# Mixture-of-experts routing in a hybrid decoder step: rows gathered by token lists in place of a scatter

**Trace summary.** The page is one execution under the profiler, slowest core; times in us unless marked ns, Lnnn a source line. Parts: engine busy times, 40 slices in busy tenths (PEclk is TensorE's granted clock), DMA queues, the critical chain, the costliest instruction groups (busy, mean ns, idle before and its releaser), DMA issues.

```text
span 1169.4 us, 25492 instructions
## 1 busy us (share of the span) xinstructions
PE 1032.6 (88%) x10314; PEld 682.5 (58%) x10314; DVE 524.2 (45%) x1352; ACT 310.6 (27%) x843; POOL 94.1 (8%) x115
## 2 busy tenths in 40 slices
PE   7999996499988399999899989989999936999985
PEld 3686454366654267777788877456655524666632
DVE  2580338122222745497545553766623461222218
ACT  0102003122323023323334332155420132322220
POOL 0010002100000300000211110311000030000011
PEclk9999997699999599999899997899999967999997
DMA  9558106999995831122322242565351099999945
GB/s 348 237 182 163 32 1 251 347 362 375 377 391 222 270 133 52 69 83 77 89 79 74 73 140 77 174 258 197 135 200 36 1 370 322 384 374 374 407 151 195
DMA packets 82845, 236.19 MB, mean 202 GB/s; under 512 B 9488, under 2 KB 50496, under 8 KB 64160
## 3 DMA queue, kind: packets, MB, share of 16 engines
q1 hardware_dynamic: 64304, 153.15, 36.3%
q0 software_dynamic: 11248, 56.14, 13.8%
q10 hardware_dynamic: 7168, 25.17, 6.5%
HBM read 201.44 MB, written 51.87 MB: 217 GB/s over the span
## 4 chain that ended last, share of the span: by engine, by line
PE 82%; DVE 7%; DMA 5%; issue 4%; POOL 1%; ACT 1%; POOLq 0%; DVEq 0%; SPq 0%; ACTq 0%
PE bank L1245 15%; PE bank L1159 9%; PE bank L1420 9%; PE bank L1269 8%; PE bank L1336 5%; PE bank L1517 4%; PE bank L1355 3%; PE bank L1227 2%; PE bank L1392 2%; DMA ring<-in_stream_dram 1%; PE bank L1770 1%; PE bank L1795 1%; DMA xrows<-x,rowi 1%; PE bank L1497 1%; PE bank L1534 1%
## 5 line engine op out<-in xcount | busy, mean ns | idle before, releaser
L1159 PE MATMUL bank<-ring,cat 128*128 128x512 f32 x256 | 112.6, 594 | 1.3 <-ACT cat L1947 1.3
L1420 PE MATMUL bank<-xT,ring 128*128 128x288 f32 x448 | 110.9, 407 | 0.0
L1420 PEld LDWEIGHTS bank<-xT,ring 128*128 128x128 f32 x448 | 84.6, 190 | 23.8 <-issue 1.1
L1245 PE MATMUL bank<-ring,work 128*32 128x128 f32 (+1 forms) x1536 | 91.7, 313 | 1.8 <-issue 1.7
L2387 DVE TENSOR_TENSOR work<-work,bank 128x192 f32<-128x192 f32 x32 | 11.3, 355 | 164.8 <-ACT work L1915 164.8
L1159 PEld LDWEIGHTS bank<-ring,cat 128*128 128x128 f32 x256 | 47.5, 190 | 57.2 <-issue 57.2
L1245 PEld LDWEIGHTS bank<-ring,work 128*32 128x32 f32 (+1 forms) x1536 | 64.5, 120 | 27.3 <-issue 12.8
L2394 DVE COPY work<-bank 64x512 f32<-64x512 f32 x64 | 44.0, 688 | 67.9 <-PE bank L1269 67.5
L1336 PE MATMUL bank<-xT,ring 128*128 128x288 f32 x256 | 63.1, 407 | 0.0
L1227 PE MATMUL bank<-const,work 96*128 96x96 f32 x256 | 30.5, 268 | 33.4 <-DMA work<-xrows 33.4
L1227 PEld LDWEIGHTS bank<-const,work 96*128 96x128 f32 x256 | 24.5, 151 | 55.5 <-DMA work<-xrows 33.9
(11 more groups left out here) (438 smaller groups left out, 1863.5 us busy)
## 6 DMA issues: line engine op xcount, KB each, us to landing
ring<-in_stream_dram SPq DMA_DIRECT2D x71, 1024.0 KB, 12.2
cat<-in_stream_dram SPq DMA_DIRECT2D x16, 1024.0 KB, 15.7
xT<-in_stream_dram SPq DMA_DIRECT2D x16, 1024.0 KB, 16.9
work<-in_stream_dram SPq DMA_DIRECT2D x16, 1024.0 KB, 17.1
by_batch<-in_pages_dram SPq DMA_DIRECT2D x128, 128.0 KB, 2.4
work<-xrows ACTq DMA_DIRECT2D x32, 384.0 KB, 8.4
yrows<-work ACTq DMA_DIRECT2D x32, 384.0 KB, 10.7
xrows<-work POOLq DMA_DIRECT2D x1, 6144.0 KB, 40.5
```

Of the source, the lines that this page charges most:

```text
L1159: i = pe.matmul(bank(n)[0:ROWS[tile], :], cat[:, k, tok(tile)], slot(w[k // 4], 4, 512)[:, k % 4, :], start=(k == 0), stop=(k == KC - 1))
L1245: i = pe.matmul(by_half[rows * q:rows * q + rows, :, to:to + width], xgT[:, e % 2, k, at:at + rows], w[:, :, width * q:width * q + width], ...
L1420: i = pe.matmul(bank(n + s)[:, 0:nn], slot(w, KC, 256)[:, k, P * (m % 2):P * (m % 2) + P], xT[:, k, a:a + nn], start=(k == 0), stop=(k == ...
```

**Starting point.**

| | us |
|---|---|
| median of 3 runs | 1169.12 (1168.68 to 1170.28) |
| the profiled execution's own time | 1171.21 |
| its span in the trace | 1169.4 |
| PE busy | 1032.6 (88%) |
| DVE busy | 524.2 (45%) |
| ACT busy | 310.6 (27%) |
| POOL busy | 94.1 (8%) |
| DMA moved | 236.19 MB, mean 202 GB/s |

**Reference program.**

```python
score  = sigmoid(x @ w_router)                  # (T, 16), one router for both layers
biased = score + bias
group  = best of 4 groups of 4 experts, by the sum of its two largest biased scores
e1, e2 = the two largest biased scores inside that group
gate_k = score[e_k] / (score[e1] + score[e2])
y      = sum_k gate_k * (silu(x @ w_gate[e_k]) * (x @ w_up[e_k])) @ w_down[e_k]
x      = layernorm(ALPHA * x + y)
```

**Modification.** One batch of five tiles is routed after tile 4 is normed. Sums, a scan and products on the lists give, for every expert, the token number that stands at each of its 96 places: `onehot[token, j, place]` times `named[token, j, expert]`, ten products on PE (`token_lists`), copied to the integer array `idx`. POOL keeps a copy of the normed rows in DRAM (`xkept`, one plain DMA for a tile as soon as it is normed), and gathers each expert's rows from it by `idx`, experts 0 to 3 at once and expert e + 4 when expert e's rows have been transposed. A place without a token has index 0 and receives row 0. `xrows`, its clearing, the scatters and ACT's loads are gone. The row numbers for the final gather, and the gates, are worked out after `idx`. `ln_params(1)` and `ln_params(3)` are issued after the first four gathers.

```diff
-FRONT = [..., ("o", 4), ("mT", 3), ("pos", 0), ("rt", 3),
-         ("mT", 4), ("rt", 4), ("pos", 1)]
+FRONT = [..., ("o", 4), ("mT", 3), ("rt", 3),
+         ("mT", 4), ("rt", 4), ("pos", 0), ("list", 0)]
...
# SP
-                        sp.wait_ge(scattered[layer], 32 * NT)
                         for i in range(2):
                             sp.wait_ge(xg_loaded[layer][i], 16)
...
# POOL, pool_mixture
-                pool.wait_ge(rows_cleared, 16)
-                pool.wait_ge(early_rows, layer + 1)
+                def gather_rows(e):
+                    pool.indirect_dma_start(
+                        out=xg[0:CAP, e % NXG, :], out_offset=None, in_=xkept,
+                        in_offset=bass.IndirectOffsetOnAxis(ap=idx[0:CAP, e:e + 1], axis=0))\
+                        .then_inc(xg_loaded[layer][e % NXG], 16)
                 for tile in range(NT):
-                    if tile == BATCHES[1][0]:
-                        pool.wait_ge(rows_ready, layer + 1)
-                    for k in range(2):
-                        pool.indirect_dma_start(out=xrows, ...).then_inc(scattered[layer], 16)
+                    pool.wait_ge(ln_done, 2 * layer * NT + tile + 1)
+                    pool.dma_start(xkept[tok(tile), :], x[0:ROWS[tile], tile, :]).then_inc(x_kept, 16)
+                landed(pool, job(f"{layer}.list0"), 1)
+                pool.wait_ge(x_kept, 16 * NT * (layer + 1))
+                for e in range(NXG):
+                    gather_rows(e)
+                ln_params(2 * layer + 1)
                 flag = is_crowded(pool, layer)
...
                 with pool.Else():
+                    for e in range(NXG, N_EXP):
+                        take(pool, ejob(layer, e - NXG, "T1"))
+                        gather_rows(e)
+                    pool.wait_ge(rows_named, layer + 1)
...
-            pool.dma_start(xrows[0:N_EXP * CAP]..., zero[0:CAP]...).then_inc(rows_cleared, 16)
-            pool.wait_ge(ln_done, NT)
-            ln_params(1)
...
# PE
+                def token_lists():
+                    n = job(f"{L}list0")
+                    claim(pe, n)
+                    for k in range(2):
+                        pe.wait_ge(slots_found, 2 * layer + k + 1)
+                        for j in range(NT * k, NT * k + NT):
+                            i = pe.matmul(bank(n)[0:CAP, 0:N_EXP], onehot[:, j, :], named[:, j, :],
+                                          start=(j == 0), stop=(j == 2 * NT - 1))
+                    done(i, n)
...
# ACT
-                    act.wait_ge(scattered[layer], 32 * NT)
-                    for e in range(NXG):
-                        load_rows(e)
...
-                            if e + NXG < N_EXP:
-                                take(act, ejob(layer, e, "T1"))
-                                load_rows(e + NXG)
...
# DVE, assign
+                step(dve.tensor_tensor_scan(flat_e(running), c("within"), flat_e(by_expert), 0.0, ALU.mult, ALU.add))
+                step(dve.tensor_tensor(based, pair, running.rearrange("p e j -> p j e"), ALU.mult))
+                step(dve.tensor_reduce(rank, based, AX.X, ALU.add))
+                for k in range(2):
+                    dve.tensor_tensor(named[:, NT * k:NT * k + NT, :], pair[:, NT * k:NT * k + NT, :], token, ALU.mult)
                 take(dve, n)
+                step(dve.tensor_tensor(based, pair, bank(n)[:, 0:N_EXP]..., ALU.mult))
+                step(dve.tensor_reduce(place, based, AX.X, ALU.add))
+                step(dve.tensor_tensor(place, place, rank, ALU.add))
+                for k in range(2):
+                    of = slice(NT * k, NT * k + NT)
+                    dve.tensor_tensor(onehot[:, of, :], c("slots")..., place[:, of]..., ALU.is_equal).then_inc(slots_found, 1)
+                give(dve.tensor_reduce(s1[:, 0:1], bank(n)[:, N_EXP:2 * N_EXP], AX.X, ALU.max), n)
...
+                n = job(f"{layer}.list0")
+                take(dve, n)
+                give(dve.tensor_copy(idx[0:CAP, :], bank(n)[0:CAP, 0:N_EXP]), n)
...
# DVE, mixture
-                route(layer, 0)
-                step(dve.memset(score[NS:P, NT - 1, :], 0.5))
                 norm_output(layer, 4)
-                assign(layer, 0)
-                route(layer, 1)
-                assign(layer, 1)
+                route(layer)
+                assign(layer)
```

More of the change, by code:

```diff
@@ L81, in constant_table @@
     put("ones", np.ones((P, P)))
-    put("rowbase", np.tile(CAP * np.arange(N_EXP) * 1.0, (P, 1)))
+    put("rowbase", np.tile(CAP * np.arange(N_EXP) - 1.0, (P, 1)))
+    put("token", i + P * np.arange(NT)[None, :] * 1.0)
+    put("slots", np.tile(np.arange(CAP) + 1.0, (P, 1)))
+    put("within", np.tile(np.arange(2 * NT) > 0, (P, N_EXP)))
     i = np.arange(P)[:, None] % CH
@@ L725, in program @@
             o += NT * N_EXP
-        nobody = view(work, o, N_EXP)
-        o += N_EXP
-        score, biased, t0, t1, sel, gates, logit, both = g_
-        both_at = o - (NT + 1) * N_EXP
-        earlier = view(work, o, 3, N_EXP)
-        o += 3 * N_EXP
+        score, biased, t0, _, _, gates, logit, both = g_
+        by_expert = view(work, 4608 + 3 * NT * N_EXP, N_EXP, 2 * NT)
+        pair = by_expert.rearrange("p e j -> p j e")
+        sel, t1 = pair[:, 0:NT], pair[:, NT:2 * NT]
         gs, gt, gm = (view(work, o + NT * NG * i, NT, NG) for i in range(3))
@@ L735, in program @@
         s2 = view(work, o + NT, NT)
-        row = view(work, o + 2 * NT, NT, 2)
+        row = view(work, o + 2 * NT, 2, NT)
         gate2 = view(work, o + 4 * NT, NT, 2)
@@ L739, in program @@
         total = view(work, o + 6 * NT, N_EXP)
-        o += 6 * NT + N_EXP
+        rank = view(work, o + 6 * NT + N_EXP, 2 * NT)
+        place = view(work, o + 8 * NT + N_EXP, 2 * NT)
+        o += 10 * NT + N_EXP
         assert o <= 5600, o
@@ L748, in program @@
         yS = view(work, o, NYS, D_MODEL)
+        onehot = view(work, o, 2 * NT, CAP)
+        named = view(work, o + 2 * NT * CAP, 2 * NT, N_EXP)
+        running = view(work, o + 2 * NT * (CAP + N_EXP), N_EXP, 2 * NT)
+        based = view(work, o + 2 * NT * (CAP + 2 * N_EXP), 2 * NT, N_EXP)
         o += NYS * D_MODEL
@@ L2283, in route @@
+                step(dve.tensor_tensor(gt, sum2[:, :, :, 0], sum2[:, :, :, 1], ALU.max))
+                step(dve.tensor_tensor(gs, gs, gt, ALU.max))
+                first_of(gm, gt, gs, s1, NG, ALU.not_equal)
+                for t in range(NT):
                     one = lambda v: v[:, t].rearrange("p (g e) -> p g e", g=NG)
```

204 lines of the change are left out of this document (87 added, 117 removed).

**Outcome.** The kernel now needs 0.87% less time.

The changed kernel takes **1159.52 us**, the median of its runs (1158.76 to 1159.74), beside 1169.7 for the kernel before on the same chip: ratio 0.9913, 95% interval 0.9891 to 0.9936, 10.2 us faster. Forecast were 1155.5, with a range of 1149.0 to 1162.5. The profiled execution took 1159.59 (span 1157.4; before 1169.4), at a mean granted clock of 0.945 (before 0.935).

The account below looks back on a forecast made before the run. The weight stream was taken to hold the experts. Starting it earlier gains 18.6 us over both layers, less 5.0 for `lnp`: 13.6 off 1169.12 gives 1155.5 us, range 1149 to 1162.5.

Parts of the forecast that it names:

- Step 1: Routing start: DVE norms tile 4 right after tile 3, so routing starts 3.84 us earlier, at 194.28 in layer 0.
- Step 2: One route of five tiles: the count is ready 6.21 us after routing starts, at 200.49 in layer 0.
- Step 3: From count to list: DVE's scan and products, PE's ten list products (3.4 us); `idx` written 7.06 us after the count.
- Step 4: From `idx` to SP's weight stream: expert 0's rows land after 4.2 us, expert 1's 1.65 later; stream starts at 213.9.
- Step 5: DMA engines beside the weight stream: `lnp` costs 2.5 us per layer, 5.0 in all; gathers replacing loads cost nothing.
- Costed at nothing: Clearing of `xrows`, kept copies, more constants, gates and row numbers, POOL's gathers beside DVE: all priced at no time.
- Rival B: Code loads after the flag's branch hold PE's first expert until 220; with routing 1 us longer per layer, 1159; chance 0.22.
- Rival C: Gathers of repeated rows cost the DMA engines more than the old loads; at 200 GB/s 1181; chance 0.05.
- A: `lnp` is free beside the weight stream, so the whole 18.6 us stays: 1150.5; chance 0.18 together with D.
- D: The weight stream does not hold the experts; PE's start alone counts, gaining 9.1 and 9.7: 1150.3; chance 0.18 with A.

Follow-up runs that it names:

- e10: Changed kernel, every expert's list replaced by 96 different row numbers; only layer 0 is read: 142.9 us from expert 0 to 15, changed kernel 143.2.
- e1: Changed kernel with `lnp` issued again ahead of the lists: 1153.6 us, ratio 0.9865 to the kernel before.
- e13: Kernel before with 16 more matmul instructions in TensorE's program, layer 0 transposes made twice for two tiles: 1167.0 us, ratio 0.9973.
- e2: Changed kernel with expert e + 4's gather asked for after expert e's gate and up product, not its transposes: 1152.1 us, ratio 0.9848 to the kernel before.
- e8: Changed kernel with ACT's store of output rows moved earlier, so that store and gather start together: 1150.3 us, ratio 0.9848 to the kernel before.
- e9: Kernel before with `lnp` moved on POOL to behind the landing of the last scatter, both layers: ratio 0.9997 to the kernel before.
- e6: Changed kernel with the 6.3 MB clearing of `xrows` put back: 1161.1 us, ratio 0.9927 to the kernel before.
- e7: Kernel before with the experts' rows loaded from POOL's queue in place of ACT's: 1166.7 us, ratio 0.9962.

**Why the prediction was nearly right, and by which steps it was not.**

- **Step 1, Step 2 and Step 3 were right**: 3.84, 6.36 for 6.21, and 7.23 for 7.06 (lists 3.35 for 3.4, clock 0.50).
- **Step 4 was 1.6 us short in layer 0.** "Expert 1's 1.65 later": the second gather takes 6.0 from its issue, 1.4 more than the 4.58 priced. The row that it named has 5.4 for the second of two such DMAs, and a quarter off the bytes takes 0.3 from that, or 0.6 if the first one's bytes count too; so 4.8 to 5.1 was what it gave, and the working of 1.65 is not shown. Without the 1.0 of the run, SP's blocks come 7.4 earlier (222.86 - 214.50 - 0.98) for the forecast 8.96. In layer 1 they come 975.40 - 958.83 - 8.5 = 8.1 earlier for 9.64. Together 15.5 for 18.6: 3.1 of the sum. That repeated rows are the reason is excluded by `e10`; the share of the engines among four gathers in flight is argued, not tried.
- **Step 5 was 4.1 us short, in "The gathers move the bytes of the loads they replace ... nothing".** `lnp` was rightly priced (2.3 and 3.1 by `e1` for 2.5), but the stretch to expert 13 grew by 4.4 and 4.7 in place of 2.5. It was not that the changed kernel lost the rate. The stretches from SP's first block to expert 13, both layers, of the kernel before and then of the changed one:

```profile
222.86:346.01 123.15, 119.88 (x1675) 75.38 (x1675) 29.48 (x52) 37.14 (x115) 0.00 (x0) 0.99 1.02 376
975.40:1097.74 122.34, 120.71 (x1676) 75.35 (x1675) 29.49 (x52) 37.14 (x115) 0.00 (x0) 0.98 1.02 379
```

```profile
214.50:342.12 127.62, 121.33 (x1676) 77.99 (x1678) 28.36 (x51) 36.57 (x112) 10.06 (x11) 0.98 1.01 373
958.83:1085.85 127.02, 121.31 (x1676) 77.53 (x1678) 28.36 (x51) 36.57 (x112) 10.07 (x11) 0.98 1.02 374
```

At those rates they hold 46.3 and 46.4 MB before, 47.6 and 47.5 after: 2.5 MB more, 2.1 of it `lnp`, which is some 6.7 us of the 9.1 at 376 GB/s; a rate some 1% lower makes the other 2.4. What lowers it is open. `e13`, with the experts of the kernel before, takes 4.2 more in its two layers as well, so the 4.1 are not shown to come of the gathers. What is shown is the way out: `e2` and `e8` take the waits away by letting store and gather run together. The premise that failed is the earlier trace rows read as if a share of 1.0 were a fixed throughput, while its last column, 379, 345 and 332 GB/s at shares of 1.03, 1.03 and 0.86, stood beside it.
- **Step 5's word that `lnp` once "landed in a stretch where no PE work waited for the DMA engines" was wrong too** (`e9`), without harm to the sum, since the start before was read off the trace with that cost inside it.
- **Costed at nothing**: right for the clearing (`e6`). The warning of the Trainium skill, SBUF — State Buffer, "Who interferes with whom", found no cost here: POOL issued its 32 gathers in 0.91 to 0.97, DVE busy or not.
- **Rival B, code, was real but free, as its own sum said**: DVE's first copy came 2.8 after the rows were turned, behind 5.95 of idle "issue" (5.66 in layer 1). By the Trainium skill, Runtime: NRT & Kernel Launch, "Instruction fetch mechanics", a taken branch can force a load before work goes on, and the wait agrees with it. TensorE's start moves; that the end does not, while weights are what the experts wait for, is argued, and no run leaves the branch out. That the time is close to this rival's 1159 is chance: it had TensorE's first expert wait until 220 for DVE's code, and DVE copied at 215.90.
- **Rival C found no support**: repeated rows cost nothing (`e10`), and with the same gathers `e8` hardly waits. The rate beside a gather falls, to 305 above, but so it does beside the kernel before's loads: 302 at 269.0 to 272.5, while a load came in, and 427 at 273.9 to 275.6, while a store went out. **A and D fell**, since PE's waits for weights did grow, from 3.2 and 1.5 us to 5.5 and 5.2.
- **What no step had**: 4.6 us between the two mixtures, 7.9 in the recurrence's last piece, 5.3 of that given back behind it, and 2.1 ahead of it. So the time, 4 us over the forecast, is 13.6 - 3.1 - 4.1 = 6.4 from the steps, and the rest mostly a gift of where TensorE's program is cut. That the time fell inside the range was luck: the two errors of 7 and 4 to 5 us had opposite signs.

**What to carry to other kernels.**

Where DMA engines are always busy, read their GB/s by stretch, not their share, and ask of each move of a small transfer which other small transfer it then runs beside: rows stored and rows loaded together on two queues cost the weights' stream less here than one behind the other. A change that shifts an engine's instruction stream can win or lose several us a long way off, so take the profile's gain apart by place before crediting the change with it, and try a kernel that shifts the stream and does nothing else. And a transfer that looks free because nobody computes meanwhile may be holding the transfer that everyone waits for.

**What the runs showed of the hardware.**

- TensorE paused for 0.4 to 2.5 us where nothing held it but, by the trace, "issue", and 16 more matmul instructions in the program some 500 us earlier moved the pause by exactly 16 products (`e13`). In all 14 kernels it went on 1.3 to 1.6 us after one load of 16,384 bytes of instructions had ended. By the Trainium skill, Runtime: NRT & Kernel Launch, "Instruction fetch mechanics", a program is fetched in blocks of 16 KiB, and crossing a block's edge is mostly hidden. The size of the load, its fixed distance from the restart, and the place that moves with the program's length agree with blocks; 2.50 us is a case where it was not hidden, beside the attention's page loads.
- Behind pauses of 1.7 to 2.5 at the first place (the kernel before, `e7`, `e9`) the clock fell to 1.2 GHz for 13.7 us, 1.0 to 2.0 after TensorE had gone on; behind pauses of 0.4 to 1.6 at the second place (the other eleven) it fell only behind the piece. Whether the pause's length or its place decides that, no run separates.
- DMA engines at a busy share of 1.02 moved 376 to 407 GB/s over the same 60 us, by the time of the small transfers alone: 423 with weights alone, 427 with a store of rows beside them, 305 with a gather beside them, 401 with both.
- An indexed gather of 96 rows of 4 KB from the POOL queue landed 4.4 us after its issue, and the second, issued 1.27 later, after 6.0. By the Trainium skill, DMA: Bandwidth & Descriptors, "Anatomy of one DMA", the estimate is 2.9; both are well above that.
